# Right side of the RWKV recurrence as one 128-row product a head, with the first level's matrix in a tile of its own

### What is the reference?

```python
def wkv_scan(state, r, w, a, b, k, v, reverse):
    def step(S, inp):
        r_t, w_t, a_t, b_t, k_t, v_t = inp
        sa = jnp.einsum('bhvk,bhk->bhv', S, a_t)
        S = S * w_t[:, :, None, :] + sa[..., None] * b_t[:, :, None, :] + v_t[..., None] * k_t[:, :, None, :]
        return S, jnp.einsum('bhvk,bhk->bhv', S, r_t)
    xs = tuple(jnp.moveaxis(t, 1, 0) for t in (r, w, a, b, k, v))
    state, y = lax.scan(step, state, xs, reverse=reverse)
    return state, jnp.moveaxis(y, 0, 1)

for d in range(N_DIR):
    rev = d == 1
    s0 = jnp.zeros((B, RWKV_HEADS, RWKV_HEAD, RWKV_HEAD), jnp.float32)
    s_ctx, yc = wkv_scan(s0, *rwkv_scan_inputs(fc, d), reverse=rev)
    _, yx = wkv_scan(s_ctx, *rwkv_scan_inputs(fx, d), reverse=rev)
```

### What was edited?

The two products of the right side become one. `old_state` (ScalarE) copies the old state into the lower 64 partitions of the values tile `uv`, and `query_keys` (ScalarE) copies the queries into the lower 64 rows of `M`, columns 64 to 127. One product a head over 128 rows, in the middle of level 2, then gives the whole right side; the product in the middle of level 1 is gone. The lower rows of `M` held the part that level 0 reads, so that part goes into a tile of its own, `own`, and `masks` writes three pieces (64x512, 64x512 and 128x512) in the place of two (128x512 each).

```diff
@@ -1780,10 +1780,10 @@
 
 
 
-    names = ("exps", "feats", "queries", "mats", "turned", "masked", "tok", "xi", "across", "nn", "wtout", "inv", "r",
+    names = ("exps", "feats", "queries", "mats", "turned", "masked", "tok", "xi", "across", "nn", "wtout", "inv", "keys", "olds", "r",
              "rout", "u", "uout", "s", "rows", "yout", "state")
     per_step = dict(exps=1, feats=1, queries=1, mats=1, turned=1, masked=1, tok=1, xi=6, across=4, nn=6, wtout=5, inv=1,
-                    r=1, rout=1, u=1, uout=1, s=1, rows=1, yout=1, state=1)
+                    keys=1, olds=1, r=1, rout=1, u=1, uout=1, s=1, rows=1, yout=1, state=1)
     sem = [dict(zip(names, k.signals(*[f"scan{d}_{n}" for n in names]))) for d in range(2)]
     bonus_done, values_ps, values_out, filled = k.signals("scan_bonus", "scan_values_ps", "scan_values_out", "scan_filled")
     NCH = SEQ // L
@@ -1808,6 +1808,7 @@
         M = [[room[:, b, d] for d in range(2)] for b in range(2)]
         NT = sb("NT", [P, KC, L])
         XI = sb("XI", [P, KC, L])
+        own = [pn[0:HD, NK_T + 4 + d].rearrange("p (h n) -> p h n", h=HEADS) for d in range(2)]
         X0 = [pn[0:HD, NK_T + 2 + d].rearrange("p (h n) -> p h n", h=HEADS) for d in range(2)]
         bk = sb("bk", [P, HEADS, L])
         uv = ctx.enter_context(nc.sbuf_tensor(f"sc_uv{l}", [P, NST, HEADS, L], F32))
@@ -1887,10 +1888,30 @@
                     w(act, d, "r", n)
                     act.activation(rhs[d][:], psR[d], ACT.Copy, scale=0.5).then_inc(sem[d]["rout"].sem, 1)
 
+                def query_keys(d, n):
+
+                    w(act, d, "queries", n)
+                    if n < 2:
+                        act.wait_ge(filled.sem, filled.at(n + 1))
+                    act.activation(M[n % 2][d][0:HD, 0, :, L:P], ra[n % 2][d][0:HD, :, 1], ACT.Copy)
+                    act.activation(M[n % 2][d][0:HD, 1, :, L:P], ra[n % 2][d][HD:P, :, 1], ACT.Copy).then_inc(sem[d]["keys"].sem, 1)
+
+                def old_state(d, n):
+
+                    for e in range(2):
+                        w(act, e, "state", n)
+                    at = uv[:, chunk(d, n)]
+                    act.activation(at[0:HD, 0:HEADS:2], S[d][0:HD], ACT.Copy)
+                    act.activation(at[0:HD, 1:HEADS:2], S[d][HD:P], ACT.Copy).then_inc(sem[d]["olds"].sem, 1)
+
                 def step(n):
                     for m in range(1, 5):
                         for d in range(2):
                             copied(d, n, m)
+                            if m == 1:
+                                old_state(d, n)
+                            if n + 1 < NST and m == 4 and d == 0:
+                                query_keys(0, n + 1)
                             if n == 0 and m == 1:
                                 exponentials(d, 1)
                             if m == 2:
@@ -1904,6 +1925,8 @@
                         w(act, d, "u", n)
                         act.activation(at[0:HD, 0:HEADS:2], psU[d][0:HD], ACT.Copy)
                         act.activation(at[0:HD, 1:HEADS:2], psU[d][HD:P], ACT.Copy).then_inc(sem[d]["uout"].sem, 1)
+                    if n + 1 < NST:
+                        query_keys(1, n + 1)
                     if n + 2 < NST:
                         exponentials(1, n + 2)
                     for d in range(2):
@@ -1919,6 +1942,8 @@
                 for j in range(NV):
                     values(j)
                 for d in range(2):
+                    query_keys(d, 0)
+                for d in range(2):
                     copied(d, 0, 0)
                 for n in range(NST):
                     step(n)
@@ -1946,11 +1971,8 @@
                     pool.memset(room[:, b], 0.0)
                     if b == 0:
                         for d in range(2):
-                            pool.tensor_copy(X0[d], k.cst("eye", HD).unsqueeze(1).broadcast_to([HD, HEADS, L]))
-                    pool.drain()
-                    for o in range(2):
-                        for d in range(2):
-                            pool.tensor_copy(room[0:HD, b, d, o, :, L:P], eye[0:HD])
+                            for to in (X0[d], own[d]):
+                                pool.tensor_copy(to, k.cst("eye", HD).unsqueeze(1).broadcast_to([HD, HEADS, L]))
                     pool.drain()
                     pool.memset(k.scratch[:, 2 + b:3 + b], 0.0).then_inc(filled.sem, 1)
                 def bonus(j):
@@ -2029,9 +2051,18 @@
                     if n < 2:
                         dve.wait_ge(filled.sem, filled.at(n + 1))
                     w(dve, d, "mats", n)
-                    kept = k.cst(f"mra{d}").unsqueeze(1).broadcast_to([P, KC, P]).bitcast(U32)
-                    for o in range(2):
-                        last = dve.copy_predicated(M[n % 2][d][:, o], kept, psA[d][:, o])
+                    kept = k.cst(f"mra{d}")
+                    src = psA[d].rearrange("p b h n -> p (b h) n")
+                    to = M[n % 2][d].rearrange("p o c n -> p (o c) n")
+
+                    def mask(rows, cols):
+                        part = kept[rows, cols]
+                        return part.unsqueeze(1).broadcast_to([part.shape[0], HEADS, L]).bitcast(U32)
+
+                    lower, upper, every = slice(0, HD), slice(HD, P), slice(0, P)
+                    dve.copy_predicated(own[d], mask(lower, slice(L, P)), src[lower, :, L:P])
+                    dve.copy_predicated(to[upper, :, L:P], mask(upper, slice(L, P)), src[upper, :, L:P])
+                    last = dve.copy_predicated(to[every, :, 0:L], mask(every, slice(0, L)), src[every, :, 0:L])
                     last.then_inc(sem[d]["masked"].sem, 1)
 
                 def add_products(d, n):
@@ -2124,7 +2155,7 @@
 
                     def operands_of(hp, r):
                         if m == 0:
-                            return place(hp, r, 1), M[n % 2][d][0:HD, r // HD, hp, L:P], X0[d][:, 2 * hp + r // HD]
+                            return place(hp, r, 1), own[d][:, r // HD * KC + hp], X0[d][:, 2 * hp + r // HD]
                         at = place(hp, r, m)
                         return place(hp, r, m + 1), NT[d][at:at + HD, hp], XI[d][at:at + HD, hp]
 
@@ -2162,16 +2193,15 @@
                     if m == 0:
                         if n:
                             rows_of_state(d, n - 1)
-                    elif m == 1:
-                        w(pe, d, "state", n)
+                    elif m == 2:
+                        if n == 0:
+                            pe.wait_ge(values_out.sem, values_out.at(NV))
+                        w(pe, d, "olds", n)
+                        w(pe, d, "keys", n)
                         pe.wait_ge(sem[d]["yout"].sem, sem[d]["yout"].at(y_read(n)))
                         for h, hp, r in heads:
-                            pe.matmul(psR[d][r:r + HD, hp], ra[n % 2][d][r:r + HD, hp, 1], S[d][r:r + HD, hp],
-                                      start=hp == 0, stop=False)
-                    elif m == 2:
-                        for h, hp, r in heads:
-                            last = pe.matmul(psR[d][r:r + HD, hp], M[n % 2][d][HD:P, h % 2, hp, L:P],
-                                             uv[HD:P, chunk(d, n), h], start=False, stop=hp == KC - 1)
+                            last = pe.matmul(psR[d][r:r + HD, hp], M[n % 2][d][:, h % 2, hp, L:P], uv[:, chunk(d, n), h],
+                                             start=True, stop=True)
                         last.then_inc(sem[d]["r"].sem, 1)
                     elif m == 3:
                         for hp in range(KC):
```

### What does the profiler show before the change?

One profiled execution on the slowest core, in us unless ns is written; L12 is line 12 of the kernel. 1 busy time (PEld: TensorE's weight loads), 2 busy tenths in 40 slices (PEclk: granted clock), 3 DMA queues, 4 the chain that ended last, 5 costly groups with the idle time before them and its releaser, 6 DMA issues. The chain is left out here.

```text
span 2554.5 us, 47659 instructions
## 1 busy us (share of the span) xinstructions
PE 2233.2 (87%) x18986; PEld 1587.9 (62%) x18986; DVE 1292.5 (51%) x2881; ACT 674.9 (26%) x1533; POOL 406.9 (16%) x489
## 2 busy tenths in 40 slices
PE   6999889889899998898898589999879978888885
PEld 4887765458844444565565578877658867655453
DVE  5888364676558876442122653344667532531113
ACT  2000155454430003132222110034454431122220
POOL 0000000235500001232221000000234400222210
PEclk9999999999999998999999899999989998898998
DMA  8443001100067524899896822222310052899994
GB/s 353 164 166 132 34 1 60 75 35 4 4 233 282 175 93 167 320 419 398 348 359 234 358 111 99 99 76 94 104 33 4 4 211 101 348 414 376 384 380 174
DMA packets 83245, 474.31 MB, mean 186 GB/s; under 512 B 17617, under 2 KB 29521, under 8 KB 52049
## 3 DMA queue, kind: packets, MB, share of 16 engines
q1 hardware_dynamic: 54704, 394.66, 39.6%
q0 software_dynamic: 28320, 76.60, 8.1%
HBM read 439.99 MB, written 61.08 MB: 196 GB/s over the span
## 5 line engine op out<-in xcount | busy, mean ns | idle before, releaser
L3007 PE MATMUL xp_psG<-moe_ring,rt_xt 128*64 128x256 f32 (+1 forms) x2048 | 331.3, 410 | 42.7 <-DMA moe_ring<-in_moe 38.8
L3007 PEld LDWEIGHTS xp_psG<-moe_ring,rt_xt 128*64 128x64 f32 (+1 forms) x2048 | 228.6, 165 | 123.4 <-issue 63.1
L3264 DVE TENSOR_TENSOR rt_sg<-rt_sg,xp_psG 128x128 f32<-128x128 f32 x84 | 24.2, 288 | 356.7 <-ACT rt_sg L3081 356.7
L3028 PE MATMUL xp_psY<-moe_ring,rt_aT 128*64 128x512 f32 (+1 forms) x512 | 161.9, 602 | 1.6 <-DVE rt_aT L3271 1.6
L724 PE MATMUL win_ps<-win_right,win_left 128*128 128x256 f32 x600 | 138.0, 380 | 2.3 <-DVE win_left L532 2.3
L724 PEld LDWEIGHTS win_ps<-win_right,win_left 128*128 128x128 f32 x600 | 113.7, 190 | 19.0 <-DVE win_left L532 2.7
L1223 POOL MEMSET ml_w<- 128x1536 f32 x4 | 5.4, 1376 | 736.4 <-POOLq L922 736.4
L2619 DVE SCALAR_TENSOR_TENSOR pr<-pr,cv_silu 128x512 f32<-128x512 f32 x168 | 118.7, 748 | 4.9 <-DMA pr<-in_ada 0.6
L2139 PE MATMUL sc_ps<-sc_NT,sc_XI 64*64 64x64 f32 x2560 | 109.4, 227 | 9.1 <-DVE sc_XI L2019 4.8
L3075 ACT ACTIVATE rt_xt<-xp_psT 128x512 f32<-128x512 f32 x168 | 90.9, 595 | 95.2 <-PE xp_psT L2992 95.1
L2134 PE MATMUL sc_ps<-sc_XI,sc_NT 64*64 64x64 f32 x2048 | 106.6, 227 | 6.2 <-issue 3.0
(11 more groups left out here) (551 smaller groups left out, 4569.3 us busy)
## 6 DMA issues: line engine op xcount, KB each, us to landing
moe_ring<-in_moe SPq DMA_DIRECT2D x128, 1536.0 KB, 14.1
win_ring<-in_win SPq DMA_DIRECT2D x20, 2048.0 KB, 8.2
pr<-in_ada POOLq DMA_DIRECT2D x24, 1024.0 KB, 5.6
cb_yg<-y_rows SPq DMA_DIRECT2D x16, 1024.0 KB, 11.8
mg_ring<-in_mg SPq DMA_DIRECT2D x16, 768.0 KB, 4.5
win_token<-in_ada SPq DMA_DIRECT2D x8, 1024.0 KB, 7.9
mg_wo<-in_wo SPq DMA_DIRECT2D x2, 4096.0 KB, 15.0
pr<-y_rows SPq DMA_DIRECT2D x8, 1024.0 KB, 17.7
```

The source lines that it names most:

```text
L3007: last = pe.matmul(psG[at:at + m, u % 2, 0:2 * P].rearrange("p (q n) -> p q n", q=2), xt[:, u % 2, c, at:at + m], ring[:, slot, c:2 * KD:K ...
L3028: last = pe.matmul(psY[at:at + m, q], aT[:, u % 2, at:at + m], ring[:, slot, 2 * KD + 4 * q:2 * KD + 4 * q + 4], start=True, stop=True)
```

### What were the times without the change?

| | |
|---|---|
| time, median of 3 runs | 2557.25 us (2554.91 to 2565.0) |
| the profiled execution: time, and its span | 2556.32 us, 2554.5 us |
| TensorE (PE) busy over the span | 2233.2 us, 87% |
| VectorE (DVE), ScalarE (ACT), GpSimd (POOL) busy | 51%, 26%, 16% |
| one step of the scan in the middle of layer 0 (631 to 659 us holds 1.4 steps): PE, DVE, ACT, POOL busy of 28 us | 25.71, 17.64, 12.45, 15.09 us |
| granted TensorE clock in that stretch | 1.00 of full |

### What was expected?

It took the scan to be bound by TensorE's nearly always occupied queue. Per step, -0.8 + 0.2 + 0.3 + 0.2 + 0.2 gave +0.1 us, taken as -0.1 after overlaps: -2 us, so 2555 us, range 2542 to 2571.

### Did it help?

Run time went up by 0.64%.

The kernel after the change takes 2577.89 us, the median of 6 runs (2570.11 to 2582.82), beside 2560.53 us for the kernel before on the same chip (6 runs). The ratio is 1.0064, with a 95% interval of 1.0041 to 1.0087: slower by 0.64%. The profiled executions have spans of 2568.3 us after and 2554.5 us before.

A forecast was written before the change was run, and what follows sets the result against it.

The forecast's parts named there:

- strongest way to the other side: In the scan, VectorE's masks and ScalarE's copies each delay a level in full: 0.9 us a step net, 2572 us; slower 0.17.
- ScalarE's copies: Two query copies of 0.38 us between level 4's copies, 0.19 us from being late; level 5 waits some 0.2 us more.
- third mask operation: On VectorE, adds about 0.68 us a direction, mostly into spare time, delaying the decay by perhaps 0.2 us.
- The saving of the one product: Removing level 1's query-state products from TensorE saves 0.4 us a direction, 0.8 us a step, 12.8 us in all.
- less overlap: On TensorE, the 128-row product overlaps less with its 64x64 neighbours: 0.2 us a step lost.
- a wait in level 1: TensorE, with direction 0's filler gone, waits at level 1 of direction 1 for VectorE's first factor: 0.3 us.

### Why was the prediction wrong?

It forecast no change, 2555 us; the kernel became 0.64% slower (2577.9 beside 2560.5 us, interval 0.41 to 0.87%). It had listed the right mechanisms and mis-sized two of them. Its own strongest way to the other side, that VectorE's longer masks and ScalarE's copies each delay a level in full, 2572 us, is nearest to what happened.

**The main cause is VectorE's third mask operation.** Masking the matrices of one direction was two operations of 128x512 and became three, two of them over only 64 partitions. The mask of 64x512 takes 0.73 to 0.74 us, the one of 128x512 0.73 us: half the partitions saved nothing, so each direction pays one more full operation a step. The page "VectorE: DVE Perf Modes" of the Trainium skill (section "Why `tensor_reduce` can't reduce along partition axis") says that the engine streams along the free dimension, each lane on its own; these two durations agree with it. With the three masks put alone into the old kernel, the time went from 2556.6 to 2577.7 us (ratio 1.0086, interval 1.0062 to 1.0110) and the two scans from 339.9 to 353.3 us. With the third mask left out of the new kernel the scans went from 356.2 to 342.7 us and the ratio from 1.0064 to 1.0017.

**The step that failed: the third mask was said to run mostly in VectorE's spare time and to delay the decay by 0.2 us a step.** It cost 0.84 us a step, 13.4 us over 16 steps. The chain is masks of both directions, sum into the state, decay, first factor, and only then can TensorE begin level 1. In steps that write output rows it had slack, 1.12 and 0.28 us in which VectorE waited for TensorE's output rows, that took two thirds of the extra 1.46 us: from the matrices to level 1 they went from 9.56 to 10.07 us. The prediction looked at one such step. In the four steps of the second layer that write no output rows TensorE has less to do in that stretch, VectorE had no idle time left between masks and factor, and 8.34 us became 10.07; the first step of each layer lost 1.7 us as well.

**ScalarE's copies were put at 0.2 us a step.** Level 5 of direction 1 now waits 1.15 us for ScalarE, because two copies of 0.42 and 0.41 us come before the copy it needs. The prediction's own rows gave more than it took: two copies of 0.38 us against 0.19 us to spare are 0.57 us. Before the change level 5 waited 0.36 us for VectorE, and the wait of 0.36 us for the inverse before the next matrices has gone, so the net loss is 0.4 us a step: twice the estimate. With these copies moved behind, the wait fell to 0.34 us and the 0.36 us came back, but the time of that kernel (2575.6 us) did not show the gain. Together with the tile of its own and the waits for both copies, ScalarE's part is larger still: two kernels that both had three masks and two products, one with these parts and one without, differ by 15.5 us of scan, or 10 us by their ratios (1.0126 and 1.0086). Not all of that is resolved: the granted clock in the two differs somewhat, and the waits named account for about 6 us (0.4 us in 14 steps).

**The saving of the one product came about, but the runs do not show the mechanism forecast.** The prediction gave it 0.8 us a step of TensorE's time, and took off 0.2 us for less overlap and 0.3 us for a wait in level 1. With the two products put back, and all else of the change kept, the scans were 12.7 us longer, 0.79 us a step, and the ratio rose from 1.0064 to 1.0126; no run separates the three terms. But in the steps at full clock the stretch from level 1 to the next matrices, in which the product stands, is only 0.47 us longer with two (10.92 beside 10.45 us), and 0.34 us of these are idle time of TensorE for which the profile shows no cause. Such idle time is 6.3 us in the scans of the kernel with the two products put back and 0.3 us after the change (8.7 us in the kernel before); the rest of the 12.7 us lies in good part in stretches at a lower clock. That the product's own time had mostly filled waits is therefore not ruled out, and that the sum of the saving met the 0.8 us is in part luck.

The account of the scan, from runs that each differ by one part: masks +13.4, ScalarE's copies with the extra tile and their waits +15.5, one product for two -12.7, together the 16.3 us measured, as they must be, since the runs form a chain from the old kernel to the new one. The single terms carry the changes of the clock between profiles, so they are good to some microseconds. The last two both rest on the kernel with two products and all copies, whose clock was the lower (0.92 in layer 1, beside 0.93 and 0.94 in the kernels it is compared with); what is firm is their sum, +2.8 us, which the kernel without the third mask measures by itself (342.7 beside 339.9 us).

**With both out of the way the loss is gone, and little is gained.** With the third mask left out and the copy of queries behind level 4's copies, a step in the middle of layer 0 went from 20.2 to 19.6 us and the kernel took 2553.0 us beside 2560.6 (ratio 0.9973, interval 0.9959 to 0.9988). Of these 7.6 us the two scans show only 1.2, and what lies outside them is not explained. That kernel does less work, so it is a measure of the two costs and not a better kernel.

### What carries over to other kernels?

Count a split VectorE operation by its free size: here a piece over 64 partitions cost as much as one over 128 (0.73 us for 512 elements a partition), so cutting one operation by partitions into two pieces paid for it twice. Before calling an engine's added work hidden, follow its chain in every kind of step, above all in those where the busiest engine has the least to do. A copy on an engine with time to spare belongs behind the results that another engine is about to need, not between them: here two copies in between made a wait of 1.15 us, and moving them brought it back to 0.34 us. When a piece of work is taken out, compare the steps at the same clock before crediting the whole difference to it.

### What did the runs show of the hardware?

Three things were not expected. Masked copies from PSUM of 64x512 and 128x512 elements took the same 0.73 us, and ScalarE's copies from PSUM of 64x256 and 128x256 elements also stood level, at 0.38 us each. Single steps of one scan (three masks, the copy of queries moved) ran at a mean granted clock of 0.85 to 0.92, between the two levels of 2.4 and 1.2 GHz, and took 21.1 to 22.4 us beside 20.1 at full clock, which is more than the effect looked for; what brought the clock down there is not shown. And in the three kernels with two products a head TensorE stood idle 14 or 15 times in its 16 steps, 0.2 to 1.3 us each and 6.3 to 8.8 us in all, with nothing in the profile to wait for; in the four with one product it did so at most twice. In layer 0 of the kernel before, six of the seven distances between these waits are 1,279 to 1,281 of TensorE's records, products and weight loads counted. What they are is not shown.
